# A decoder trunk whose opening is regrouped around its first weight unit, with one fused product in its last norm

## The diff under test

- The first weight unit is loaded in two halves (K-chunks 0 to 3 and 4 to 7), and split in halves; the gain of the first norm is loaded ahead of it, the other vectors behind the second unit, and the memory input is issued by the load queue behind the third unit instead of by ScalarE.
- The first squares: tile 0 on ScalarE, tile 1 on VectorE, each in one piece. The first scaling: tile 0 on VectorE, tile 1 on ScalarE.
- Only the first gain is transposed before the activations; the other vectors are transposed after the first unit. 11 and 7 products of the identity with itself are put around that transpose.
- The first unit runs chunk by chunk (`first_unit`): for each K-chunk both halves of the columns.
- The first activation bank is used in two pieces, chunk 0 and chunk 1, in two banks.
- In the last expert's turn eight VectorE additions move from units 16 to 23 to units 13, 14, 17, 18, 21, 22, 25 and 26.
- In the last norm VectorE multiplies by the gain ahead of the scale for one piece only; for the other three it multiplies by scale and gain in one instruction after the scale. ScalarE does one piece instead of two.

```diff
+EARLY_AT = (13, 14, 17, 18, 21, 22, 25, 26)
+WARM_UP = (11, 7)
...
 # loads
-            sp.dma_start(wdst("a", 0), wsrc(*units[0])).then_inc(raw_landed[0], 16)
+            sp.dma_start(rows[0:DEPTH * KC, 0, :], g_mix.rearrange("l (k p) -> (l k) p", p=P)).then_inc(gmix_in, 16)
+            sp.dma_start(wdst("a", 0)[:, 0:4], wsrc(*units[0])[:, 0:4]).then_inc(first_half, 16)
+            sp.dma_start(wdst("a", 0)[:, 4:8], wsrc(*units[0])[:, 4:8]).then_inc(raw_landed[0], 16)
+            sp.dma_start(wdst("b", 1), wsrc(*units[1])).then_inc(raw_landed[1], 16)
...
+                if n == 3:
+                    sp.dma_start(mem_in, mem[0].rearrange("(t p) d -> p t d", p=P)).then_inc(mem_in_s, 16)
...
 # ScalarE
-            squares(norm_id("mix", 0), xs, BY_TILE, lambda i, t: (x_in[t], 16))
-            hi(0)
-            act.dma_start(mem_in, mem[0].rearrange("(t p) d -> p t d", p=P)).then_inc(mem_in_s, 16)
+            act.wait_ge(x_in[0], 16)
+            a.activation(xn[:, 0, :], xs[:, 0, :], ACT.Square, scale=D ** -0.5,
+                         accum_out=ss[:, 0, 0, 0:1]).then_inc(sq_done, 2)
+            act.wait_ge(first_half, 16)
+            a.activation(WH[:, 0, 0:1024], raw[0][:, 0:1024], ACT.Copy).then_inc(hi_half, 1)
+            act.wait_ge(rstd_ready, 1)
+            a.activation(xn[:, 1, :], xs[:, 1, :], ACT.Copy, scale=rs[:, 0, 1:2]).then_inc(x1_scaled, 1)
             act.wait_ge(vec_ready, 1)
-            norm_hi("mix", 0)
+            for b in range(4):
+                act.wait_ge(*full(("norm", 0, b)))
...
+                if b == 1:
+                    act.wait_ge(raw_landed[0], 16)
+                    a.activation(WH[:, 0, 1024:2048], raw[0][:, 1024:2048], ACT.Copy).then_inc(hi_ready, 1)
...
 # VectorE
-            norm_scale(norm_id("mix", 0), xs)
-            lo(0)
+            v.scalar_tensor_tensor(xn[:, 1, :], xs[:, 1, :], 1.0 / D, xs[:, 1, :], ALU.mult, ALU.mult,
+                                   accum_out=ss[:, 0, 1, 0:1]).then_inc(sq_done, 2)
+            dve.wait_ge(sq_done, 4)
+            v.tensor_scalar(vv[:, 0, :], ss[:, 0, :, 0], EPS, None, ALU.add).then_inc(var_ready, 1)
             dve.wait_ge(*full(("vec",)))
-            v.tensor_copy(vec[:, 0:VROWS], bank[0][:, 0:VROWS]).then_inc(c_cnt, 1)
-            v.tensor_copy(bias[:, :], bank[0][:, 504:504 + NE]).then_inc(c_cnt, 1)
-            v.tensor_copy(vec[:, VROWS:], bank[0][:, P:P + DEPTH * TAPS * CC]).then_inc(vec_ready, 1)
+            v.tensor_copy(vec[:, 0:DEPTH * KC], bank[3][:, 0:DEPTH * KC]).then_inc(vec_ready, 1)
+            dve.wait_ge(rstd_ready, 1)
+            v.tensor_scalar(xn[:, 0], xs[:, 0], rs[:, 0, 0:1], None, ALU.mult).then_inc(xn_ready, 2)
+            dve.wait_ge(hi_half, 1)
+            v.tensor_tensor(WL[:, 0, 0:1024], raw[0][:, 0:1024], WH[:, 0, 0:1024].bitcast(F32),
+                            ALU.subtract).then_inc(lo_half, 1)
...
-                    if last and 16 <= i < 24:
-                        add_early(i - 16)
+                    if last and i in EARLY_AT:
+                        add_early(EARLY_AT.index(i))
...
 # VectorE, last norm
-            for r in range(4):
+            v.tensor_tensor(xv, xv, fin_gain[:, 0:4, :], ALU.mult).then_inc(gained, 1)
+            norm_var(N)
+            dve.wait_ge(rstd_ready, N + 1)
+            for r in range(1, 4):
                 m, t = divmod(r, 2)
-                dve.wait_ge(sq_done, 4 * N + r + 1)
-                if r == 3:
-                    norm_var(N)
-                xv = xs[:, t, m * 512:m * 512 + 512].rearrange("p (c s) -> p c s", c=4)
-                v.tensor_tensor(xv, xv, fin_gain[:, 4 * m:4 * m + 4, :], ALU.mult).then_inc(gained, 1)
-            for m in range(2):
-                v.tensor_scalar(xn[:, 1, ms], xs[:, 1, ms], rs[:, N, 1:2], None, ALU.mult).then_inc(out_ready, 1)
+                v.scalar_tensor_tensor(xn[:, t, ms].rearrange("p (c s) -> p c s", c=4),
+                                       xs[:, t, ms].rearrange("p (c s) -> p c s", c=4), rs[:, N, t:t + 1],
+                                       fin_gain[:, 4 * m:4 * m + 4, :], ALU.mult, ALU.mult).then_inc(out_ready, 1)
...
 # TensorE
-            norm_T("mix", 0)
-            pe.wait_ge(rows_in, 16 * (8 + 1 + 1))
+            for i in range(WARM_UP[0]):
+                te.matmul(bank[2][:, 0:P], ident[:, :], ident[:, :], start=True, stop=True)
+            pe.wait_ge(gmix_in, 16)
+            done(te.transpose(ps[:, 0:R0], rows[0:R0, 0, :], ident[0:R0, 0:R0]), ("vec",))
+            for i in range(WARM_UP[1]):
+                te.matmul(bank[2][:, 0:P], ident[:, :], ident[:, :], start=True, stop=True)
...
+            def first_unit():
+                ps = claim(("a", 0, 0))
+                for k in range(KC):
+                    if k % 4 == 0:
+                        pe.wait_ge(*((lo_ready, 1) if k else (lo_half, 1)))
+                    pe.wait_ge(ht_lo if k else first_lo, k // 2 + 1)
+                    for ct in range(2):
+                        cs = slice(ct * P, ct * P + P)
+                        ins = mm3(ps[:, ct * S:ct * S + S], wh[:, k, cs], wl[:, k, cs], XH[:, k, :], XL[:, k, :],
+                                  (k, ct) == (0, 0), (k, ct) == (KC - 1, 1), True)
+                done(ins, ("a", 0, 0))
...
+                if n == 0:
+                    first_unit()
+                    other_vectors()
```

More of the change, by code:

```diff
@@ L131, in trunk @@
     plan = BankPlan()
-    plan.add(("vec",), 0)
+    plan.add(("vec",), 3)
+    plan.add(("vec2",), 3)
     def norm_id(kind, L):
@@ L139, in trunk @@
     plan_norm("mix", 0)
+    plan.add(("chunk1",), 1)
     for (kind, L, j) in units:
@@ L398, in trunk @@
                              "gather_lo", "y_hi", "y_lo", "out_ready", "stored"))
+        first_half, hi_half, lo_half, gmix_in, x1_scaled, first_hi, first_lo = (sem(n) for n in (
+            "first_half", "hi_half", "lo_half", "gmix_in", "x1_scaled", "first_hi", "first_lo"))
         gained, out_scaled = sem("gained"), sem("out_scaled")
@@ L490, in read @@
             kind, *r = label
-            if kind == "vec":
-                return vec_ready, 1
+            if kind in ("vec", "vec2"):
+                return vec_ready, 1 if kind == "vec" else 4
+            if kind == "chunk1":
+                return ht_lo, 1
             if kind == "norm":
@@ L586, in _ @@
                 sp.dma_start(xs[:, t, :], x[0].rearrange("(t p) d -> p t d", p=P)[:, t]).then_inc(x_in[t], 16)
-            sp.dma_start(wdst("a", 0), wsrc(*units[0])).then_inc(raw_landed[0], 16)
-            r = 0
-            for src in (g_mix, g_xattn, g_mem, g_ffn, pool_scale, b_dw, conv_ln_g, conv_ln_b):
+            sp.dma_start(rows[0:DEPTH * KC, 0, :], g_mix.rearrange("l (k p) -> (l k) p", p=P)).then_inc(gmix_in, 16)
+            sp.dma_start(wdst("a", 0)[:, 0:4], wsrc(*units[0])[:, 0:4]).then_inc(first_half, 16)
+            sp.dma_start(wdst("a", 0)[:, 4:8], wsrc(*units[0])[:, 4:8]).then_inc(raw_landed[0], 16)
+            sp.dma_start(wdst("b", 1), wsrc(*units[1])).then_inc(raw_landed[1], 16)
+            r = DEPTH * KC
+            for src in (g_xattn, g_mem, g_ffn, pool_scale, b_dw, conv_ln_g, conv_ln_b):
                 v = src.rearrange("l (k p) -> (l k) p", p=P)
@@ L595, in _ @@
             sp.dma_start(brow[:, :], b_router).then_inc(rows_in, 16)
-            for n, (kind, L, j) in list(enumerate(units))[1:]:
+            for n, (kind, L, j) in list(enumerate(units))[2:]:
+                if n == 3:
+                    sp.dma_start(mem_in, mem[0].rearrange("(t p) d -> p t d", p=P)).then_inc(mem_in_s, 16)
                 if n >= RING_A:
@@ L672, in _ @@
                          ).then_inc(gfin_in, 16)
-            for m in range(2):
-                sp.wait_ge(out_ready, m + 1)
-                sp.dma_start(out[0].rearrange("(t p) d -> p t d", p=P)[:, 1, m * 512:m * 512 + 512],
-                             xn[:, 1, m * 512:m * 512 + 512]).then_inc(stored, 16)
+            for r in range(1, 4):
+                m, t = divmod(r, 2)
+                sp.wait_ge(out_ready, r)
+                sp.dma_start(out[0].rearrange("(t p) d -> p t d", p=P)[:, t, m * 512:m * 512 + 512],
+                             xn[:, t, m * 512:m * 512 + 512]).then_inc(stored, 16)
             sp.wait_ge(stored, 4 * 16)
@@ L885, in copy_hi @@
                 a.activation(out, in_, ACT.Copy).then_inc(s, 1)
-            squares(norm_id("mix", 0), xs, BY_TILE, lambda i, t: (x_in[t], 16))
-            hi(0)
-            act.dma_start(mem_in, mem[0].rearrange("(t p) d -> p t d", p=P)).then_inc(mem_in_s, 16)
-            act.wait_ge(vec_ready, 1)
-            act.wait_ge(c_one, 1)
-            norm_hi("mix", 0)
+            act.wait_ge(c_one, 1)
+            a.activation(unused[:, 0:1], ones[:, 0:1], ACT.Square)
+            act.wait_ge(x_in[0], 16)
[5 more added lines that the diff above has]
+            a.activation(xn[:, 1, :], xs[:, 1, :], ACT.Copy, scale=rs[:, 0, 1:2]).then_inc(x1_scaled, 1)
```

(116 more changed lines are left out.)

## The program it belongs to

```python
def rmsnorm(x, g):
    xf = x.astype(jnp.float32)
    y = xf * lax.rsqrt(jnp.mean(xf * xf, axis=-1, keepdims=True) + EPS)
    return (y * g.astype(jnp.float32)).astype(x.dtype)

for i in range(DEPTH):
    h = rmsnorm(x, g_mix[i])
    u_pool, v_conv, gate_logits = jnp.split(h @ w_in[i], split_at, axis=-1)
    ...                      # pooling mixer, conformer conv, gates
    x = x + (gate_pool * y_pool + gate_conv * y_conv) @ w_mix_out[i]
    h = rmsnorm(x, g_xattn[i])
    x = x + memory_cross_attention(h, rmsnorm(mem, g_mem[i]), w_xq[i], w_xkv[i], w_xo[i])
    h = rmsnorm(x, g_ffn[i])
    x = x + (swiglu(h, ...) if i % 2 == 0 else moe_swiglu(h, ...))   # top 2 of 8 experts
return rmsnorm(x, g_final)
```

## Baseline

| | before |
|---|---|
| time, median of 3 runs | 1464.66 us (1464.15 to 1464.69) |
| time of the profiled execution | 1463.53 us |
| its span | 1461.7 us |
| TensorE (PE) busy | 1420.4 us, 97% |
| VectorE (DVE) busy | 1145.3 us, 78% |
| ScalarE (ACT) busy | 909.8 us, 62% |
| first matmul of the first unit starts | 16.91 us |
| matmuls of the first unit | 48, each 128x128 by 128x256 |
| last store issued | 1458.58 us |

### One profiled run, no edit

One profiled execution on the slowest core, in us unless ns is written; L12 is line 12 of the kernel. 1 busy time (PEld: TensorE's weight loads), 2 busy tenths in 40 slices (PEclk: granted clock), 3 DMA queues, 4 the chain that ended last, 5 costly groups with the idle time before them and its releaser, 6 DMA issues.

```text
span 1461.7 us, 20187 instructions
## 1 busy us (share of the span) xinstructions
PE 1420.4 (97%) x7551; PEld 1226.0 (84%) x7551; DVE 1145.3 (78%) x1045; ACT 909.8 (62%) x825; POOL 72.2 (5%) x108
## 2 busy tenths in 40 slices
PE   6999999999999998998999999999999999999997
PEld 6998898888879997886888888888888888888875
DVE  6897855564547997745888888888889889898997
ACT  6444455544344435554677777777777777777774
POOL 1005000000000004000400000000000000000100
PEclk9999999999999999999999999999999999999998
DMA  9565953555554554547899999999999999999990
GB/s 293 171 190 173 340 207 116 185 189 194 181 198 148 190 171 145 173 141 305 306 394 354 400 397 368 392 369 390 395 362 393 378 381 395 361 395 387 379 369 29
DMA packets 189207, 413.13 MB, mean 283 GB/s; under 512 B 8830, under 2 KB 94174, under 8 KB 189150
## 3 DMA queue, kind: packets, MB, share of 16 engines
q1 hardware_dynamic: 184078, 397.62, 75.1%
q0 software_dynamic: 3328, 12.58, 2.3%
q10 hardware_dynamic: 1744, 2.13, 0.4%
HBM read 397.10 MB, written 15.20 MB: 282 GB/s over the span
## 4 chain that ended last, share of the span: by engine, by line
PE 82%; issue 10%; DVE 3%; ACT 2%; POOL 2%; DMA 1%; POOLq 0%; ACTq 0%; SPq 0%; DVEq 0%
PE bank L1569 26%; PE bank L1571 26%; PE bank L1570 26%; PE bank L1897 1%; DVE WL L1138 1%; DVE arena L1183 1%; ACT WH L850 1%; PE bank L1799 0%; PE bank L1818 0%; DMA xrows<-ysb 0%; POOL xn L740 0%; PE bank L1904 0%; PE bank L1602 0%; PE bank L1586 0%; PE bank L1861 0%
## 5 line engine op out<-in xcount | busy, mean ns | idle before, releaser
L1460 DVE TENSOR_TENSOR WL<-arena,WH 128x2048 fp32r<-128x2048 f32 x262 | 596.9, 2291 | 81.2 <-ACT WH L1064 81.2
L1064 ACT ACTIVATE WH<-arena 128x2048 fp32r<-128x2048 f32 x262 | 502.7, 1919 | 127.6 <-PE bank L1571 127.5
L1569 PE MATMUL bank<-WH,XH 128*128 128x512 f32 x1008 | 397.0, 394 | 0.5 <-issue 0.3
L1571 PE MATMUL bank<-WH,XL 128*128 128x512 f32 x1008 | 393.1, 390 | 0.0
L1570 PE MATMUL bank<-WL,XH 128*128 128x512 f32 x1008 | 392.6, 389 | 0.0
L1138 DVE TENSOR_TENSOR WL<-arena,WH 128x2048 fp32r<-128x2048 f32 x109 | 248.5, 2283 | 108.7 <-ACT WH L850 108.7
L850 ACT ACTIVATE WH<-arena 128x2048 fp32r<-128x2048 f32 x109 | 205.9, 1894 | 61.0 <-PE bank L1571 58.9
L1571 PEld LDWEIGHTS bank<-WH,XL 128*128 128x128 f32 x1008 | 189.2, 188 | 39.9
L1569 PEld LDWEIGHTS bank<-WH,XH 128*128 128x128 f32 x1008 | 189.4, 188 | 39.4 <-issue 1.1
L1570 PEld LDWEIGHTS bank<-WL,XH 128*128 128x128 f32 x1008 | 189.5, 188 | 38.0
L1569 PE MATMUL bank<-XH,WH 128*128 128x256 f32 x592 | 169.4, 286 | 5.1 <-DVE XL L1160 3.4
(11 more groups left out here) (246 smaller groups left out, 1357.3 us busy)
## 6 DMA issues: line engine op xcount, KB each, us to landing
arena<-in_w_moe_gu SPq DMA_DIRECT2D x128, 1024.0 KB, 5.4
arena<-in_w_moe_down SPq DMA_DIRECT2D x88, 1024.0 KB, 7.2
arena<-in_w_moe_gu SPq DMA_DIRECT2D x96, 512.0 KB, 6.1
arena<-in_w_in SPq DMA_DIRECT2D x28, 1024.0 KB, 4.9
arena<-in_w_ffn_gu SPq DMA_DIRECT2D x44, 512.0 KB, 4.6
arena<-in_w_xkv SPq DMA_DIRECT2D x16, 1024.0 KB, 5.3
arena<-in_w_ffn_down SPq DMA_DIRECT2D x11, 1024.0 KB, 4.8
arena<-in_w_mix_out SPq DMA_DIRECT2D x8, 1024.0 KB, 5.0
```

The source lines that it names most:

```text
L1064: a.activation(WH[:, (NA + i) % HL, :], raw[s], ACT.Copy).then_inc(hi_ready, 1)
L1460: v.tensor_tensor(WL[:, (NA + i) % HL, :], raw[(i % NM) % RING_M], WH[:, (NA + i) % HL, :].bitcast(F32), ALU.subtract).then_inc(lo_ready, 1)
L1569: te.matmul(out, ah, bh, start=start, stop=False, skip_group_check=shared)
L1571: return te.matmul(out, al, bh, start=False, stop=stop, skip_group_check=shared)
```

## Expected

The prediction took TensorE to set the time, by when its unbroken work starts and what follows its last product. Gains of 6.4 + 0.7 + 0.2 = 7.3 us gave 1457.3 us, range 1454.9 to 1460.0.

## On the chip

The edit saved 0.51% of the run time.

The changed kernel takes 1456.09 us (median of five runs, 1455.62 to 1457.45) where the kernel before takes 1464.15 us in the five runs that stand beside them. The ratio is 0.9949, with a 95% interval of 0.9938 to 0.9960: 7.5 us faster, between 5.9 and 9.1 (the ratio is estimated from all the runs; the two medians lie 8.1 us apart).

The account below looks back on a forecast made before the run.

Parts of the forecast that it names:

- the opening: Start of the kernel: the second unit, started near 24.1 before, starts near 17.7, so 6.4 us are gained and kept.
- The scale at 7.6, x scaled by 9.0, the first matmul at 10.5: Opening: estimated times in us with vectors out of the chain and squares, scaling and splits spread over two engines.
- The weights are not what it waits for: Opening: TensorE's wait is not for the first unit's weights, since their split starts at 8.75 us.
- The second unit's low part ends last, near 17.7: Opening, after the first unit ends near 16: VectorE's low part, 2.25 us, is the last wait before the second unit.
- The last norm: Kernel's end: variance about 0.9 us earlier, three fused products of about 0.7, last store near 1457.8, 0.7 us gained.
- The moved additions: Last expert's turn: moving eight VectorE additions to other units gives 0.2 us at most.
- The way to the other side: First two units: gaps between chunks keep the lower clock for 96 matmuls, 8.6 us, ending at 1466.0; slower given 0.04.

Follow-up runs that it names:

- the columns in turn: The changed kernel with the first unit's products one half of the columns over all eight chunks, then the other: 1458.88 us, ratio 0.9965.

## Review

### Why the prediction was right, and where its terms were wrong

The prediction was 1457.3 us with a range of 1454.9 to 1460.0, and 1456.09 was measured. Its sum was 6.4 us for the opening, 0.7 for the last norm, and at most 0.2 for eight VectorE additions of the last expert's turn, which move from consecutive weight units to pairs of units, 7.3 in all; the traces give 4.4, 1.1 and 1.6, 7.15 in all. The total was right because a term too large by 2.0 stood beside two that were too small by 1.8. That is luck.

**The main cause.** TensorE sets the time, and its unbroken work begins earlier: its first matmul starts at 12.55 us instead of 16.91, the second weight unit at 19.69 instead of 24.22, and the transposes of the memory rows right behind it at 25.54 instead of 29.98. The gain lies between x being scaled and the first matmul: 1.70 us (10.85 to 12.55) instead of 7.30 (9.61 to 16.91); less the 1.24 by which x was scaled later, that is the 4.36 us of the first matmul. Two causes of that have a run of their own. The larger in the kernel's time is the order of the chain: the parameter vectors and twelve of the sixteen transposes no longer stand there. With them put back ahead of the first activation split that stretch was 4.46 us (10.26 to 14.72), the transposes of the memory rows started 1.97 later, and the ratio to the kernel before rose from 0.9949 to 0.9970. The smaller is that the transposes run 0.12 apart behind the 18 identity products: without these the stretch was 3.15 us (10.74 to 13.89), but TensorE then no longer waited in the middle of the unit, and the transposes of the memory rows started only 0.76 later. Behind the first matmul the order of the first unit by K-chunk is worth 1.45 us up to the second unit: with one half of the columns after the other TensorE stopped twice in the first pass. These stretches are each read from one execution of a kernel, and they need not add up. With the opening's changes alone the kernel was 4.1 us (2.6 to 5.4) faster, of 7.5 for all. The identity products are worth nothing by themselves: put alone into the kernel before they changed its time by a ratio of 0.9996 (0.9986 to 1.0005). What the load in halves, the new order of the loads and the sharing of work between engines bring, each by itself, no run shows.

**"The scale at 7.6, x scaled by 9.0, the first matmul at 10.5": wrong by 2 us.** The scale was first used at 8.36, x was scaled by 10.85, and the first matmul came at 12.55. Spreading squares and scaling over two engines did not bring x forward: it was scaled 1.2 us later than the 9.61 of the kernel before. Two things were not seen. First, sharing the squares brought nothing: x's second tile landed only at 5.93 us, VectorE's square of it ended with its sum at 7.17, and the variance followed at 7.21, against 7.12 before. Second, the first half of the weights landed at 8.76, when the whole unit had landed at 8.75 before. ScalarE splits that half before it scales tile 1, so the scaling started at 9.72, and TensorE waited 1.41 us for it. "The weights are not what it waits for" was thus true of the kernel before and not of the changed one. VectorE stood idle from 9.11 to 9.85 meanwhile; at the 0.75 us that it took for tile 0 it would have had both tiles scaled by about 9.9, an estimate that no run tests. When nothing was issued behind the first half until it had landed, it landed at 7.37. So its lateness comes from the loads queued behind it, and not from its size. The Trainium skill, in "DMA: Bandwidth & Descriptors", section "Queues, rings and completion order", says that an engine takes its descriptors in ring order, but that a later one may finish its write before an earlier one, and that completion is not first in, first out per issuing engine; that leaves room for 8.76 against 7.37, though no run here shows at which step of the transfer the 1.4 us go.

**"The second unit's low part ends last, near 17.7": wrong in kind, by little.** The low part was ready at 19.43 us (the split of 2.29 from 17.14), and TensorE came free at 19.69, without any wait. The prediction had VectorE pace the first unit. In fact TensorE ran the first four chunks without a wait, 0.12 from matmul to matmul; half a weight split (13.88, 1.22) and the next activation split made it wait 0.38 us ahead of the fifth, and from 16.04 on 24 matmuls run 0.12 apart with everything ready. Even so, from the first matmul to the second unit it took 7.14 us where 7.2 were said, so all of the 2.0 by which the opening's gain is 4.4 and not 6.4 is the lateness of the first matmul. To gain more there the first matmul itself would have to come earlier; in a run of the opening's changes alone the first half happened to land at 7.83 and the second unit began at 18.77, but TensorE then waited 0.4 us for the memory rows, which the loads bring next.

**The last norm: right in mechanism, 0.7 said, 1.13 measured.** The variance came 1.00 earlier (0.9 was said), counted from the last eight matmuls. GpSimd's step from variance to products took 1.01 instead of 1.37, which was not counted. Products and stores took 0.23 more, as said (0.2, the difference of 0.9 and 0.7): three fused products of 0.69 behind one another are longer than two on each of two engines.

**The moved additions: 0.2 at most said, 1.6 measured.** This is the term that was most wrong in proportion. The table of waits for TensorE's matmuls shows 0.6 us there. The waits of the weight loads show 2.0 in the same stretch, and the last expert's turn is 78.76, 78.80 and 78.84 us in the three kernels with the additions in consecutive units, and 77.10 to 77.19 in the five with the additions in pairs. Busy time hides this: the profile models the end of a matmul, so TensorE counts as 98% busy in a stretch (1402 to 1430 us before) in which the starts of its matmuls show gaps of 0.43, 0.79, 0.59 and 0.79 us where 0.23 is the rule.

**The way to the other side** that was named, gaps between chunks that keep the clock at its lower level through two units, did not come: the matmuls of the changed kernel's first unit are 0.12 apart. Gaps between chunks did not do it even where they were longer: with one half of the columns after the other TensorE stood still for 0.36 and 1.19 us between chunks, and the matmuls behind were still 0.12 apart. What did bring the clock down is a longer wait ahead of the unit. With the identity products alone in the kernel before, TensorE waited 3.27 us there, the clock behind it was 0.50, and 23 of the 48 matmuls ran 0.213 apart. The change has no such wait, and it does not need the identity products for that: without them the unit also ran at 0.12 from its first matmul.

### What to carry to other kernels

Ask of a kernel's opening not which engine is slow but which work stands ahead of the first product without belonging to it: parameter vectors, later chunks of a transpose. Before work is shared with a second engine, ask what that engine must do first: here ScalarE's share of the scaling stood behind a weight split that waited for its load. Spread side work on a helper engine that runs at nearly the main engine's pace: eight additions of 0.75 us cost 1.6 us more in consecutive units than in pairs with two units between. And read the main engine's waits from the spacing of its starts and from its weight loads, not from its busy time.

### What was not expected of the hardware

Work ahead of a wait does not always keep TensorE's clock up behind it. In the kernel before with the identity products alone, 15 transposes ran 0.12 apart (1.86 us from 9.85), and behind a wait of 3.27 us the granted clock was 0.50 (1.2 GHz) for 5.1 us; behind a wait of 1.93 us, in the kernel with the vectors put back, the matmuls were 0.12 apart. Matmuls of 256 columns are 0.213 us apart at the lower level and 0.120 at the upper. The Trainium skill, in "TensorE: Matmul & The Clock Gate", section "Wait — 56ns, not 53.3ns?", gives columns over 1.2 GHz, and columns over 2.4 GHz plus 2.5 ns; that would be 0.213 and 0.109, so the trace agrees at the lower level and lies 0.011 above it at the upper.

The same instructions also get a different clock in different executions, far from the change. Between 140 and 150 us TensorE stands still for 2.9 us, and the granted clock of that stretch was 1.00 in the changed kernel's execution, 0.77 with the opening's changes alone and 0.80 with the columns in turn. From the memory transposes to the second group of eight transposes ahead of layer 1's cross-attention these three took 586.41, 587.58 and 587.04 us, and the kernel before, whose clock around the same wait was 0.83 (144 to 154 us), 585.87. So more than a microsecond of the time is decided there from one execution to the next; the clock at this one place does not explain it, and the cause is open.

GpSimd's step on 128x2 values took 0.72 us with VectorE standing still beside it (in the opening before, at 7.43, and in the changed kernel's end) and 1.11 with VectorE in a product of 128x512 values (in the end before, and again with the old end put back, 1452.94). That product reads two inputs from SBUF. The Trainium skill, in "GPSIMD Engine Reference", section "1. Specifications", says that GpSimd shares its SBUF interfaces with VectorE and is in contention with VectorE's instructions with two SBUF inputs; 1.11 against 0.72 agrees, though no run here separates the port from other causes.

A load of 0.5 MB issued at 2.19 us landed at 8.76, 8.65, 8.07 and 7.83 us in four runs of kernels with the same loads: the opening's length is not the same in every execution by nearly a microsecond.
